# A decoder block rewritten feature-major, with the score bias added on VectorE

**Profiler page.** How to read it: one execution, slowest core, us unless ns; L and a number is a source line. 1 busy time by engine, 2 the same in 40 slices (tenths; PEclk the granted TensorE clock), 3 DMA queues, 4 the chain that set the end, 5 groups by cost and what they waited for, 6 DMA issues and landing times.

```text
span 5274.6 us, 57773 instructions; the slowest of 8 cores (5223.5 to 5274.6 us)
## 1 busy us (share of the span) xinstructions
PE 3613.1 (69%) x20021; PEld 1781.3 (34%) x20320; DVE 1933.1 (37%) x4776; ACT 954.5 (18%) x2105; POOL 409.9 (8%) x375
## 2 busy tenths in 40 slices
PE   0134277541259975999999487540399759999997
PEld 0022233331224432444444243320244324444443
DVE  3723311667322233223232302678422332322324
ACT  0044131530011104000101232520011031001011
POOL 0010121110010000000000031100000000000000
PEclk9986688555579987999999787555699879999998
DMA  9232555049365261445445554000463523444543
GB/s 151 61 114 68 79 79 50 1 71 154 71 82 72 40 126 29 68 80 80 73 71 80 146 65 45 1 17 24 52 80 44 118 43 64 80 67 78 80 76 108
DMA packets 454394, 381.53 MB, mean 72 GB/s; under 512 B 138976, under 2 KB 443104, under 8 KB 443744
## 3 DMA queue, kind: packets, MB, share of 16 engines
q0 software_dynamic: 438416, 281.56, 39.0%
q1 hardware_dynamic: 15696, 96.25, 5.3%
HBM read 636.26 MB, written 23.07 MB: 125 GB/s over the span
## 4 chain that ended last, share of the span: by engine, by line
PE 59%; DVE 14%; DMA 13%; issue 7%; ACT 6%; POOL 1%; DVEq 0%; ACTq 0%; SPq 0%; POOLq 0%
PE pb L802 17%; PE pb L813 17%; PE pb L760 12%; DMA wsl<-w_ada 6%; PE pb L784 4%; PE pb L590 4%; DVE yt L1034 2%; ACT junk L837 2%; DVE stat L1305 1%; DMA wsl<-w_out 1%; ACT ptile L921 1%; PE pb L603 1%; PE pb L613 1%; DMA ws<-w_sp 1%; ACT xh L844 1%
## 5 line engine op out<-in xcount | busy, mean ns | idle before, releaser
L813 PE MATMUL pb<-wsl,hid 128*128 128x512 bf16 x4016 | 881.1, 379 | 19.5 <-DVE hid L1026 15.3
L802 PE MATMUL pb<-mg,wsl 128*128 128x512 bf16 x4012 | 884.2, 380 | 5.2 <-issue 0.9
L813 PEld LDWEIGHTS pb<-wsl,hid 128*128 128x128 bf16 x4096 | 400.2, 98 | 500.4 <-issue 19.0
L802 PEld LDWEIGHTS pb<-mg,wsl 128*128 128x128 bf16 x4096 | 401.6, 98 | 486.4 <-issue 5.8
L1026 DVE TENSOR_TENSOR tmpw<-pb,rowb 128x512 f32<-128x512 f32 x320 | 221.4, 692 | 680.2 <-PE pb L813 519.9
L760 PE MATMUL pb<-h,ws 128*128 128x512 bf16 x2008 | 462.1, 380 | 2.1
L1026 DVE TENSOR_TENSOR hid<-rl 128x512 bf16<-128x512 f32 x256 | 177.3, 692 | 714.6 <-ACT rl L1007 714.6
L1007 ACT ACTIVATE rl<-pb 128x512 f32<-128x512 f32 x256 | 152.8, 597 | 1411.2 <-PE pb L802 1411.2
L579 PE MATMUL pb<-identb,xh 128*128 128x128 bf16 x768 | 76.9, 281 | 474.8 <-ACT xh L844 473.3
L760 PEld LDWEIGHTS pb<-h,ws 128*128 128x128 bf16 x2048 | 201.0, 98 | 243.7 <-issue 3.7
L548 PE MATMUL pb<-cs,wsl 128*128 128x1 bf16 x1536 | 44.2, 165 | 289.9 <-DMA wsl<-w_ada 260.5
(11 more groups left out here) (246 smaller groups left out, 4000.3 us busy)
## 6 DMA issues: line engine op xcount, KB each, us to landing
wsl<-w_ff POOLq DMA_DIRECT2D x64, 2048.0 KB, 14.7
wsl<-w_ada POOLq DMA_DIRECT2D x24, 2048.0 KB, 25.5
ws<-w_in POOLq DMA_DIRECT2D x32, 1024.0 KB, 13.8
wsl<-w_in POOLq DMA_DIRECT2D x8, 2048.0 KB, 28.6
xst<-xp SPq DMA_DIRECT2D x16, 1024.0 KB, 6.0
wsl<-w_in POOLq DMA_DIRECT2D x64, 256.0 KB, 9.6
xst<-x SPq DMA_DIRECT2D x16, 1024.0 KB, 8.7
acc<-x SPq DMA_DIRECT2D x16, 1024.0 KB, 18.0
```

Of the source, the lines that this page charges most:

```text
L802: mm = t.matmul(pb[b][:], lhsT=slotD[i][:, kc, mc * 128:(mc + 1) * 128], rhs=mg[:, kc, half * 512:(half + 1) * 512], start=kc == 0, stop=k ...
L813: mm = t.matmul(pb[b][:], lhsT=hid[:, kc, t8 * 128:(t8 + 1) * 128], rhs=slotD[i][:, kc, :], start=kc == 0, stop=kc == 15)
```

**Timings so far.**

| | before |
|---|---|
| time, median of 3 runs | 5290.97 us (5287.74 to 5328.56) |
| profiled execution, span of the slowest core | 5274.6 us (all cores 5223.5 to 5274.6) |
| TensorE busy | 3613.1 us, 69% |
| VectorE busy | 1933.1 us, 37% |
| ScalarE busy | 954.5 us, 18% |
| mean granted TensorE clock, core 0 | 0.838 |
| chain that ended last | PE 59%, DVE 14%, DMA 13%, issue 7%, ACT 6% |

**Computes.**

```python
cs = silu(c); mod = cs @ w_ada + b_ada            # w_ada: 2048 x 12288
sh1, sc1, g1, sh2, sc2, g2 = split(mod, 6)
h = rmsnorm(x) * (1 + sc1) + sh1
q, k, v, u, gate_a, gate_s = split(h @ w_in + b_in)  # 1024, 256, 256, 512, 2048, 2048
# window 128, 16 query heads on 4 key heads, 128-query blocks on 256 keys
scores = q k^T / 8 + bias(head, query, key), masked to the band
m = max(max(scores), sink); p = exp(scores - m)
p = p / (sum(p) + exp(sink - m)); attn = p v
y = S5 state-space layer(u)                      # 32 groups, 64 complex states
z = gelu(y); z = z * sigmoid(z @ w_glu + b_glu)
merged = sigmoid(gate_a) * (attn @ w_attn_proj) + sigmoid(gate_s) * (z @ w_ssm_proj)
x = x + g1 * (merged @ w_out)
h2 = rmsnorm(x) * (1 + sc2) + sh2
x = x + g2 * (square(relu(h2 @ w_ff1)) @ w_ff2)  # 2048 -> 8192 -> 2048
out = rmsnorm(x)
```

**Change tried.** The program is new; it computes the same function. What differs:

- x, the output and the residual are feature-major, packed on the host in units of 256 tokens; there are no transposes. Sums of squares over features are ScalarE squares, VectorE adds and a small matmul with ones, and the reciprocal root is spread by a matmul with ones on a diagonal.
- Weights are packed on the host into tiles of up to 2 MB of float32, in five slots.
- Own tokens are two passes of 1024. The prefix is eight units of 256 tokens, run between the first pass's u, k, v and its q; its final state is formed by a tree.
- The scan is a hardware scan along time in a rotated frame, in place of eight doubling steps.
- One loop of 66 steps a pass holds the attention (two heads a step), the gate products (16 matmuls a step), the SSM outputs, the GLU and, in the first pass, 20 of the 48 tiles of w_ada. 12 more stand in the merge and w_out stages and in the first MLP product.
- The attention's bias is added by VectorE to the scores of both heads, 128x512 from PSUM into SBUF; before, an identity matmul added it in PSUM. The maximum is taken over that copy.
- Sigmoids are written with tanh. The second pass's first normalisation runs during the MLP of the first.
- w_out and both MLP products have features as output rows; the residual is updated by one VectorE operation a group.

The core of the diff (all of `pe`, `act`, `dve` and `pool` is replaced):

```diff
+        def load(key, src, frees, frees_key, view=None):
+            if counts["known"]:
+                i = min(range(NSLOT), key=lambda s_: -1 if held[s_] is None else counts["step_of"][held[s_][0].name, held[s_][1]])
+            else:
+                i = len(order) % NSLOT
+            order.append(key)
+            if held[i] is not None:
+                g.wait_ge(held[i][0].sem, held[i][0].at(held[i][1]))
+            held[i] = (frees, frees_key)
+            slot_of[key] = i
+            dst = (ring if view is None else view)[i]
+            g.dma_start(out=dst[:].rearrange("p a b -> p (a b)"), in_=src).then_inc(w_in[i].sem, w_in[i].up(key, 16))
+
+        def ada(sec, n):
...
+            for T in range(16):
+                load(("g", p, T), dram["w_ga" if T < 8 else "w_gs"][T % 8], mm_g, (p, 4 * T + 3))
+                if T == 4:
+                    load(("glu", p), dram["w_glu"], mm_glu, (p, 3, 1), ring_g)
+                if p == 0:
+                    for s_ in (4 * T + 1, 4 * T + 3):
+                        if s_ in ADA_Y:
+                            ada(*ADA_Y[s_])
...
+        sums(("p", 0), sumx, 2)
+        for n in range(8):
+            for g2 in range(2):
+                t.wait_ge(a_xg.sem, a_xg.at(n))
+                t.wait_ge(d_xg.sem, d_xg.at(n))
+                i = slot_of["u", 0, g2]
+                b = nproj % 2
+                nproj += 1
+                fill(b, (d_ut, (n, g2)))
+                for c2 in range(2):
+                    for kc in range(16):
+                        mm = t.matmul(pb[b][:, c2 * 256:(c2 + 1) * 256], lhsT=ring[i][:, kc, c2 * 128:(c2 + 1) * 128], rhs=hp[n % 2][:, kc, :],
+                                      start=kc == 0, stop=kc == 15)
+                mm.then_inc(mm_p.sem, mm_p.up(("pre", n, g2)))
+                if g2 == 0:
+                    spread(("p", n), dgx, 2, (a_rsb, ("p", n)))
+            if n < 7:
+                sums(("p", n + 1), sumx, 2)
+            if n % 4 == 3:
+                t.wait_ge(a_up.sem, a_up.at((n, 1)))
+                for c in range(4):
...
+            for s_ in range(66):
+                if s_ < 64:
+                    nb, hp_ = s_ // 8, s_ % 8
+                    first = p == 0 and nb == 0
+                    b = 2 + s_ % 2
+                    fill(b, (d_b, (p, s_)))
+                    mm = t.matmul(pb[b][:], lhsT=q[p][:, hp_, nb * 128:(nb + 1) * 128], rhs=kz[:, hp_ // 4, :, nb * 128:nb * 128 + 256],
+                                  start=True, stop=not first)
+                    if first:
+                        mm = t.matmul(pb[b][:], lhsT=identb[:], rhs=amb[:].unsqueeze(1).to_broadcast([128, 2, 256]), start=False, stop=True)
+                    mm.then_inc(mm_s.sem, mm_s.up((p, s_)))
+                if s_ in UNIT_C:
+                    c, jh = UNIT_C[s_]
+                    if s_ == 3:
+                        t.wait_ge(fir_in.sem, fir_in.at(p))
+                        t.wait_ge(d_scan.sem, d_scan.at(p))
...
+                if s_ < 64:
+                    T, mc, hf = s_ // 4, (s_ % 4) // 2, s_ % 2
+                    i = tile(("g", p, T))
+                    fill(s_ % 2, (d_g, (p, s_)))
+                    for kc in range(16):
+                        mm = t.matmul(pb[s_ % 2][:], lhsT=ring[i][:, kc, mc * 128:(mc + 1) * 128], rhs=h[p][:, kc, hf * 512:(hf + 1) * 512],
+                                      start=kc == 0, stop=kc == 15)
...
+                if 1 <= s_ < 65:
+                    sj = s_ - 1
+                    t.wait_ge(a_p.sem, a_p.at((p, sj)))
+                    t.wait_ge(d_pd.sem, d_pd.at((p, sj)))
+                    fill(4, (a_pt, (p, sj)))
+                    for jk in range(2):
+                        for e2 in range(2):
+                            lo = (jk * 2 + e2) * 128
+                            mm = t.matmul(pb[4][:, lo:lo + 128], lhsT=pr[sj % 2][:, e2, jk * 128:(jk + 1) * 128], rhs=dgt[sj % 2][:, e2, :],
+                                          start=True, stop=True)
+                    mm.then_inc(mm_pt.sem, mm_pt.up((p, sj)))
+                if s_ >= 2:
+                    sj = s_ - 2
+                    nb, hp_ = sj // 8, sj % 8
+                    a = hp_ // 4
+                    t.wait_ge(a_pt.sem, a_pt.at((p, sj)))
+                    if sj % 2 == 0:
+                        fill(5, (a_o, (p, sj + 1)), (d_o, (p, sj + 1)))
+                    for jk in range(2):
+                        mm = t.matmul(pb[5][:, (sj % 2) * 256:(sj % 2) * 256 + 256], lhsT=vT[:, nb + jk, a * 128:(a + 1) * 128],
+                                      rhs=pT[sj % 2][:, jk, :, :].rearrange("p a b -> p (a b)"), start=jk == 0, stop=jk == 1)
+                    mm.then_inc(mm_o.sem, mm_o.up((p, sj)))
+                if p == 0:
+                    if s_ - 1 in ADA_LAST:
...
+                    if s_ in ADA_Y:
+                        ada(*ADA_Y[s_], 7)
...
+            for m in range(16):
+                i = tile(("m", p, m // 2))
+                ms = slice((m % 2) * 128, (m % 2 + 1) * 128)
+                for hf in range(2):
+                    cols = slice(hf * 512, (hf + 1) * 512)
+                    b = (n % 3) * 2
+                    n += 1
+                    fill(b, (d_gl, (p, m, hf, 0)))
+                    for kc in range(8):
+                        mm = t.matmul(pb[b][:], lhsT=ring_m[i][:, kc, ms], rhs=q[p][:, kc, cols], start=kc == 0, stop=kc == 7)
+                    mm.then_inc(mm_m.sem, mm_m.up((p, m, hf, 0)))
+                    fill(b + 1, (d_gl, (p, m, hf, 1)))
+                    for kc in range(4):
+                        mm = t.matmul(pb[b + 1][:], lhsT=ring_m[i][:, 8 + kc, ms], rhs=zf[p][:, kc, cols], start=kc == 0, stop=kc == 3)
+                    mm.then_inc(mm_m.sem, mm_m.up((p, m, hf, 1)))
+                if p == 0 and m % 2 and m // 2 in ADA_M:
+                    ada(3, ADA_M[m // 2], 7)
+
+            def group(what, s4, key, b, by, i, mc, src, cols, ready=None):
+                fill(b, by)
+                for kc in range(16):
+                    if ready is not None:
+                        ready(kc)
+                    mm = t.matmul(pb[b][:], lhsT=ring[i][:, kc, mc * 128:(mc + 1) * 128], rhs=src[:, kc, cols], start=kc == 0, stop=kc == 15)
+                mm.then_inc(s4.sem, s4.up(key))
...
+            for ig, (m, hf) in enumerate(WO):
+                def merged(kc):
+                    t.wait_ge(d_mg.sem, d_mg.at((p, kc, hf)))
+
...
+                    group("f1", mm_f1, (p, gq, ig), MB["f1", p, gq, ig], (a_rl, (p, gq, ig)), tile(("f1", p, gq, m // 2)), m % 2, h2[p],
+                          slice(hf * 512, (hf + 1) * 512), normed if gq == 0 and ig in (0, 8) else None)
...
+                    group("f2", mm_f2, (p, gq, ig), MB["f2", p, gq, ig], (d_f2, (p, gq, m, hf)), tile(("f2", p, gq, m // 2)), m % 2, hid[p],
+                          slice(hf * 512, (hf + 1) * 512), hidden if ig < 2 else None)
...
+            for s_ in range(66):
+                if s_ < 64:
+                    i = s_ % 2
+                    for e2 in range(2):
+                        a.wait_ge(d_s.sem, d_s.at((p, s_)))
+                        if s_ >= 2:
+                            a.wait_ge(mm_pt.sem, mm_pt.at((p, s_ - 2)))
+                        ins = a.activation(out=pr[i][:, e2, :], in_=sx[i][:, e2, :], func=AF.Exp,
+                                           bias=st[i][:, e2:e2 + 1], scale=1.0, accum_out=st[i][:, 2 + e2:3 + e2])
+                    ins.then_inc(a_p.sem, a_p.up((p, s_)))
+                    a.wait_ge(d_e.sem, d_e.at((p, s_)))
+                    a.activation(out=st[i][:, 10:12], in_=st[i][:, 8:10], func=AF.Exp).then_inc(a_es.sem, a_es.up((p, s_)))
+                if s_ in UNIT_C:
+                    c, jh = UNIT_C[s_]
+                    i = ((s_ - 3) // 2) % 2
+                    a.wait_ge(d_y.sem, d_y.at((p, c, jh)))
+                    a.activation(out=y2[i][:], in_=yt[i][:], func=AF.Square).then_inc(a_y.sem, a_y.up((p, c, jh)))
+                if s_ - 1 in UNIT_C:
+                    c, jh = UNIT_C[s_ - 1]
+                    i = ((s_ - 4) // 2) % 2
+                    a.wait_ge(d_yc.sem, d_yc.at((p, c, jh)))
+                    a.activation(out=y2[i][:], in_=y2[i][:], func=AF.Tanh, scale=0.7978845608028654).then_inc(a_gelu.sem, a_gelu.up((p, c, jh)))
+                if s_ in GLU:
+                    mc, hf = GLU[s_]
+                    a.wait_ge(mm_glu.sem, mm_glu.at((p, mc, hf)))
+                    a.activation(out=pb[6][:], in_=pb[6][:], func=AF.Tanh, bias=hglu[:, mc:mc + 1], scale=0.25).then_inc(
+                        a_glu.sem, a_glu.up((p, mc, hf)))
+                if s_ >= 2:
+                    sj = s_ - 2
+                    i = sj % 2
+                    a.wait_ge(mm_pt.sem, mm_pt.at((p, sj)))
+                    if sj >= 2:
+                        a.wait_ge(mm_o.sem, mm_o.at((p, sj - 2)))
```

(162 more changed lines are left out.)

2525 lines of the change are left out of this document (1265 added, 1260 removed).

**Outcome.** Change in run time: -29.5%.

The kernel takes 3733.64 us (median of 4 runs, 3732.04 to 3737.64) against 5309.77 us for the kernel before in the same comparison: a ratio of 0.705 (95% interval 0.7025 to 0.7075). The kernel before varied more beside the first four experiments, so their ratios have wide intervals. The variants are therefore compared by their own times, which agree within 4 us, except for one execution of the identity variant (3684.12 us, the others 3663.56 to 3666.73). The profiled spans are 3730.5 us and 5274.6 us, 1544 us apart.

A forecast was written before the change was run, and what follows sets the result against it. TensorE bounds the old kernel only in its large products and waits elsewhere; merge, w_out and MLP 2176 us, attention loops 920, second pass's projections 112 and scan 30, start 630 and tail 30 sum to 3898; predicted 3900, range 3700 to 4150.

The forecast's parts named there:

- the mechanism: Whole kernel: outside its large products TensorE waits; gates, SSM outputs and 20 w_ada tiles move into the attention loop.
- the largest uncertain term: Both attention loops: a mean of 7.2 us a step, 460 us a pass, 920 us in all.
- a ring of VectorE and ScalarE: Attention loop: serial evictions, bias add, maximum, exponentials, copy and tanh, 4.2 us, with small operations and handovers 6.2 us.
- The start: Setup to first attention step: 630 us, from 220 setup, 120 own projections, 200 prefix, 90 queries and scan.
- Merge, w_out and MLP: After each attention loop: 4992 matmuls a pass, 1088 us, 2176 us for two passes.
- The second pass's front: Before the second attention loop: 512 projection matmuls, 112 us, and 30 us for the scan.
- The tail: End of the kernel: 30 us.
- The attention loops: Both passes: 7.2 us a step on average, 460 us a pass, 920 us in all.
- an ordinary step: Attention loop step before SSM, GLU and w_ada work: 6.2 us in series, with about 4.6 us of TensorE matmuls.
- SSM, GLU and w_ada: Work inside the attention loop: raises the mean step from 6.2 to 7.2 us.
- The bias add on VectorE: Attention loop, in the serial ring: 0.69 us over 128 steps, 88 us; TensorE would have had room for an identity matmul.
- The way to a slower kernel: Attention loop: ring and TensorE alternate at clock 0.50, 18 us a step, 5300 us; slower by over 1% had chance 0.01.

The follow-up runs named there:

- the first four experiments: Against the changed kernel: bias by identity matmul, 3666.73 us; no bias, 3652.87; gates in their own loop, 4185.81; SSM outputs and GLU outside too, 4262.61.
- the identity variant: The changed kernel with an identity matmul on TensorE in place of VectorE's bias add: 3666.73 us, ratio 0.6937.

**Why the prediction was right, and which steps of it missed.**

**The main cause.** The prediction said that the time falls because TensorE stops waiting, and put the kernel at 3900 us in a range of 3700 to 4150. It took 3733.64 us, ratio 0.705: the direction and the mechanism were right, and the time lies only 34 us above the range's lower end, as the largest uncertain term was too high. TensorE's idle time fell from 1661.5 to 508.9 us, its busy time from 3613.1 to 3221.6. The largest part, 872 us of the 1544 between the profiled spans, lies between the first attention step and the end of merge of both passes, 1805 us before and 933 after. That part was taken apart by putting overlapped work back in series. With the gate products in a loop of their own behind the attention the kernel took 4185.81 us, 452 us more: 1024 matmuls a pass, 223 to 224 us alone, hardly lengthen the attention loop (373 us without and 375 us with them in the second pass), where a ring of VectorE and ScalarE sets the step. With the SSM outputs and the GLU outside as well, the profiled span grew by another 80 us (4180.9 to 4261.1, one execution). With 20 of w_ada's 48 tiles ahead of the loop instead of inside it, the kernel took 3834.55 us, 101 us more. So overlap in the attention loop is worth 531 us by the first two together and 101 us by the third. If the two add up, which no run tried, that is some 630 of the 1544 us, the largest single cause.

**What was not overlap in this loop** is read from the stages and was not tried by itself. With attention, SSM and gates in series, the stretch from attention to merge was 1461 us for both passes (744 and 717) against 1805; w_ada was still overlapped in it. Behind these 344 us stand larger sums with both signs. In the second pass stage A and scan had taken 172 us, TensorE busy for 20, and in the first w_ada with stage A and scan 247 us; both stretches are gone, as 20 tiles of w_ada went into the loop and the new scan runs beside the query projections, all but its last 13 us a pass. The SSM outputs with the GLU take 56 and 57 us in series against 146 and 151 before. The attention alone got longer, as told below. Outside the stretch, w_out with the second norm fell from 233 and 230 us to 114 and 115. TensorE is busy for 113.95 of the 114; before, in the second pass, it had waited 42.0 us for normalised rows to transpose, 41.5 us for VectorE to take its results, and 12.0 us for weights. The way from the first MLP to the second attention fell from 285 to 121 us, as the second pass's norm runs in the MLP, which took 912 us for 900. The start fell from 895 to 616 us.

**The attention itself got slower.** In series it takes 356 us in the second pass against 235 before, both at clock 0.50. In the new loop the bias add stands ahead of the maximum, which the runs price at 81 us for both passes; that is a third of the difference. Two more causes are possible, and neither was tried. The transposed probabilities of both heads share one PSUM bank and one copy on ScalarE, where each head had a bank of its own before, and VectorE copied one of them. And that copy comes late by the order of ScalarE's program: in one step of the second pass its input was ready 2501.16 us into the trace, but it is placed behind the exponentials of the next step and started at 2505.04, after ScalarE had stood idle for 2.77 us. The rewrite gains because the longer loop is filled, not because the loop is short.

**Step by step.**

- Merge, w_out and MLP were put at 2176 us: measured 2214 (87, 114 and 912; 91, 115 and 895). The 38 us over it lie in the stretches that also hold w_ada tiles and the sums and spreads of the norms; they were left out of the term.
- The start was put at 630 us: 616. The second pass's front, 112 us of projections and 30 for the scan: 121 us, as most of the scan ran beside the query projections and its last 13 us in the attention loop. The tail was put at 30 us: 25. These errors and the 38 us nearly cancel.
- The attention loops were put at 7.2 us a step, 460 us a pass: 380 and 375 us, under 6 a step. This term is 165 us too large, about the whole miss from 3898 to the span of 3731. The step that failed is what was put in series for an ordinary step: it was priced at 6.2 us, and the steps without SSM and GLU work took 5.12 in the second pass. Gate eviction (0.69 us), bias add, maximum and the two exponentials do follow each other, as said. But ScalarE's copy (0.57 us) and the gates' tanh (0.64 us), put at 1.2 us, run while VectorE forms sum, reciprocal and diagonal. TensorE's small products, which wait for that copy, were left out of the ring; in one step of two they end level with the eviction, in the other VectorE is the later by 0.7 us.
- In the same term SSM, GLU and w_ada were put at one us a step, 64 us a pass. The 30 steps that hold the SSM outputs and the GLU took 6.41 us in the second pass, 39 us over ordinary ones in all, and w_ada at most 7 us.
- The bias add on VectorE was put in the ring at 88 us in all, with room on TensorE for an identity matmul. Without any bias the kernel took 3652.87 us, 81 us less; with the bias by an identity matmul 3666.73 us. So the add costs 81 us, the identity matmul 14, and the change would be 67 us faster without this part of it.
- The way to a slower kernel, ring and TensorE taking turns at clock 0.50 for 18 us a step, did not come about: in the changed kernel the loops ran at clock 0.96 and 0.95 with TensorE busy for 322 of 380 and 305 of 375 us. The price was also too high by the prediction's own terms: a ring of 7.2 us and 4.6 us of TensorE at half clock make 16.4.

**The clock is part of what overlap gives.** With the gates outside, TensorE was busy for 123 of 373 us in the second loop at granted clock 0.54; with them inside, for 305 of 375 at 0.95. Eight unread matmuls a step in the loop without gates raised its clock to 0.84 and took it from 373 to 356 us, and the whole kernel from 4185.81 to 4135.51 us. So part of what the separate loops lose, at least 50 of 452 us, is that the ring's small products run slower on an otherwise idle TensorE: from the transposing products to the end of the scores a step takes 1.5 us there and 1.1 us in the changed kernel. The rest is overlap for the most part: beside the loops with unread matmuls, 362 and 356 us, those with the gates are 18 and 19 us longer, for 223 to 224 us of gate work a pass. The Trainium skill, "TensorE: Matmul & The Clock Gate", section "What's actually happening", says that a hardware monitor sets TensorE's clock by how busy it was recently, at one of two levels, 1.2 or 2.4 GHz. These loops agree: the mean clock of a loop rose with the work in it, from 0.54 over 0.84 to 0.95 of 2.4 GHz.

**What to carry to other kernels.**

When two or three engines form a serial ring with a small load on TensorE, put a large product that depends on none of it into the same loop: here 224 us of matmuls a pass lengthened it by 2 us, and by 19 us against the same loop with its clock held up by unread matmuls. To size such a loop, follow one step through its waits and through the order of each engine's program. What an engine does beside the ring may cost nothing, as the tanh here, or come right ahead of the ring's next operation, as the eviction of the gates on VectorE. A wait for a buffer is a reason to look at where its release stands in the other engine's program, and not only at the number of buffers. An operation inside the ring is worth moving to the engine with slack even where it is cheap there already: 0.69 us a step on VectorE cost 81 us over 128 steps, the same add as a matmul 14 us.

**What the runs showed of the hardware that was not expected.**

- More matmuls made a kernel faster: 1024 whose results nobody reads took 50 us off 4186 us, because the granted clock of those loops rose from 0.53 to 0.85.
- A loop at granted clock 0.53 with TensorE busy for 150 of 395 us was longer than the same loop with 1024 more matmuls in it, at clock 0.96: 395 against 380 us in the first pass.
- 20 tiles of 2 MB, a few of them already in their slots, took 111 us of their own with the DMA engines at 97%, and at most 7 us of the loop's time beside the attention, where the engines' share was 58% over 380 us.
